# The Hyena bias in the spectrum of the filter, and a gate of one product

**Profiler page.** How to read it: one execution, slowest core, us unless ns; L and a number is a source line. 1 busy time by engine, 2 the same in 40 slices (tenths; PEclk the granted TensorE clock), 3 DMA queues, 4 the chain that set the end, 5 groups by cost and what they waited for, 6 DMA issues and landing times.

```text
span 1949.3 us, 18411 instructions
## 1 busy us (share of the span) xinstructions
PE 1709.7 (88%) x5518; PEld 962.1 (49%) x5518; DVE 1515.2 (78%) x3564; ACT 606.5 (31%) x1441; POOL 481.8 (25%) x516
## 2 busy tenths in 40 slices
PE   5999999987999987989899989979989987777786
PEld 5778467774654433333343668645544433333232
DVE  6899996787777778988887686678777778776755
ACT  2565662422222323323332111022322223322221
POOL 0000000003333433333333000023433333333331
PEclk9999999998999999899999999989999999999999
DMA  8333116779999999999999674579999999999996
GB/s 345 111 127 119 54 46 258 283 276 423 424 426 427 426 420 421 381 427 411 416 412 425 275 304 164 221 289 423 426 427 427 426 420 427 417 427 404 427 424 281
DMA packets 95171, 666.10 MB, mean 342 GB/s; under 512 B 11323, under 2 KB 13020, under 8 KB 15328
## 3 DMA queue, kind: packets, MB, share of 16 engines
q0 software_dynamic: 73728, 536.90, 66.0%
q1 hardware_dynamic: 21344, 128.03, 17.1%
HBM read 663.78 MB, written 1.11 MB: 341 GB/s over the span
## 4 chain that ended last, share of the span: by engine, by line
PE 44%; DMA 27%; DVE 19%; issue 4%; ACT 2%; PEld 1%; POOL 1%; PEldq 0%; DVEq 0%; SPq 0%; POOLq 0%; ACTq 0%
DMA expert_rows<-in_p_uv,chosen_experts 25%; PE bank L1047 21%; DVE dot_products L2225 5%; PE bank L1015 4%; PE bank L803 3%; PE bank L1157 2%; DVE conv_work_or_state L1851 2%; DVE silu_c_row_and_products L1659 2%; PE bank L847 2%; PE bank L863 1%; PE bank L874 1%; PE bank L1233 1%; PE bank L1197 1%; PE bank L1186 1%; ACT weight_diagonal L1508 1%
## 5 line engine op out<-in xcount | busy, mean ns | idle before, releaser
L1047 PE MATMUL bank<-expert_rows,weight_diagonal 128*128 128x512 f32 x2048 | 967.3, 617 | 166.6 <-ACT weight_diagonal L1508 164.1
L1270 POOL DMA_INDIRECT expert_rows<-in_p_uv,chosen_experts x512 | 481.6, 941 | 1441.2 <-PE bank L1047 784.0
L2225 DVE SCALAR_TENSOR_TENSOR dot_products<-expert_rows,bank 128x1024 f32<-128x1024 f32 x512 | 625.0, 1221 | 251.4 <-DMA expert_rows<-in_p_uv,chosen_experts 236.5
L1047 PEld LDWEIGHTS bank<-expert_rows,weight_diagonal 128*128 128x128 f32 x2048 | 383.9, 195 | 683.5 <-issue 398.4
L1508 ACT ACTIVATE weight_diagonal<-constants,expert_weights 128x128 f32<-128x128 f32 x512 | 177.8, 394 | 246.7 <-DVE expert_weights L2159 236.1
L1500 ACT ACTIVATE expert_gelu<-expert_dots 128x2 f32<-128x2 f32 x258 | 52.3, 203 | 618.3 <-DVE dot_products L2225 617.9
L803 PE MATMUL bank<-mixer_input_T_hi,weights_hi 128*128 128x512 f32 (+1 forms) x192 | 74.7, 389 | 22.1 <-DVE mixer_input_T_lo L1743 14.8
L1851 DVE SCALAR_TENSOR_TENSOR conv_work_or_state<-conv_work_or_state,channel_vectors 128x252 f32<-128x252 f32 (+1 forms) x192 | 82.5, 431 | 4.4
L1157 PE MATMUL bank<-hyena_input_T,hyena_weight_block 128*128 128x256 f32 x320 | 71.0, 380 | 3.2 <-DMA hyena_weight_block<-in_h_in_blocks 3.2
L803 PE MATMUL bank<-mixer_input_T_lo,weights_hi 128*128 128x512 f32 (+1 forms) x192 | 72.6, 378 | 0.0
L803 PE MATMUL bank<-mixer_input_T_hi,weights_lo 128*128 128x512 f32 (+1 forms) x192 | 72.4, 377 | 0.0
(11 more groups left out here) (303 smaller groups left out, 2047.7 us busy)
## 6 DMA issues: line engine op xcount, KB each, us to landing
weight_block<-in_ada_rows SPq DMA_DIRECT2D x24, 1024.0 KB, 4.8
weight_block<-in_m_in_blocks SPq DMA_DIRECT2D x20, 1024.0 KB, 4.8
hyena_weight_block<-in_ada_rows SPq DMA_DIRECT2D x16, 1024.0 KB, 6.7
hyena_weight_block<-in_h_in_blocks SPq DMA_DIRECT2D x12, 1024.0 KB, 6.9
weight_block<-in_wq_blocks SPq DMA_DIRECT2D x11, 1024.0 KB, 8.9
weight_block<-in_m_out_blocks SPq DMA_DIRECT2D x8, 1024.0 KB, 5.0
expert_rows<-in_p_uv,chosen_experts POOLq DMA_INDIRECT x512
hyena_weight_block<-in_h_out_blocks SPq DMA_DIRECT2D x4, 1024.0 KB, 7.8
```

The costliest lines, as they stand in the source:

```text
L1047: last = mm(ps[b][:, :], dg[n % DIAG][:, :], uv[slot][:, D + h * 512:D + (h + 1) * 512], start=(r == 0 and k == 0), stop=end)
L1270: pool.indirect_dma_start(uv[slot][:, :], None, A[f"p_uv{l}"], bass.IndirectOffsetOnAxis(ap=chosen[:, s_, k:k + 1], axis=0)).then_inc(uv_l ...
L2225: stt(prod[:, :], uv[slot][:, 0:D], 1.0, rows_t, ALU.mult, ALU.mult, accum_out=dots[:, s_, k + j:k + j + 1]).then_inc(sem("dots_done"), 1)
```

**Old kernel.**

| | before |
|---|---|
| time, median of 3 | 1950.01 us |
| profiled execution, span of its instructions | 1949.3 us |
| PE busy | 1709.7 us (88%) |
| DVE busy | 1515.2 us (78%) |
| ACT busy | 606.5 us (31%) |
| POOL busy | 481.8 us (25%) |
| DMA, mean over the span | 342 GB/s |
| chain that ended last: PE, DMA, DVE | 44%, 27%, 19% of the span |

**Computes.**

```python
def hyena_mixer(h, ...):
    hf = hyena_filters(L, ...)                       # rfft of the filters, (L + 1, 2, D)
    x1, x2, v = jnp.split(short_conv_centred(h @ w_in, conv_w, conv_b), 3, axis=-1)
    zz = x1 * fft_long_conv(v, hf[:, 0], fbias[0])
    zz = x2 * fft_long_conv(zz, hf[:, 1], fbias[1])
    return zz @ w_out

def fft_long_conv(u, hf, bias):
    y = irfft(rfft(u, n=2 * L) * hf[None], n=2 * L)[:, :L]
    return y + u * bias
```

**Change tried.** The rows of the bias are loaded for each piece, over all partitions, into a free part of DVE's scratch tile. Where a real part of a spectrum (0, 1, 4) has been written, one more DVE operation adds the bias to it, since a product of the signal with the bias is a constant added to the filter's spectrum. `order_gate` then multiplies the PSUM bank by the gate's rows, for two channel tiles in one operation, and writes the signal. The waits on the gate follow the bank's own count.

```diff
+    order_bias = halves(dotj[:, D // 2:D])
...
-        hyt = lnt[:, 0, :].rearrange("p (c t) -> p c t", c=2)
...
             for side in range(2):
                 sp.dma_start(w3[:, side, :, :], halves(c[:, side, h * 512:(h + 1) * 512])).then_inc(sem("filter_weights_in"), 16)
+            if m:
+                sp.wait_ge(sem("spectrum_biased"), 3 * m)
+            sp.dma_start(order_bias, A["h_bias"][0, o, h * 512:(h + 1) * 512].partition_broadcast(P).rearrange("p (r c) -> p r c", r=2)).then_inc(sem("order_bias_in"), 16)
             if o == 0:
                 sp.dma_start(delta, A["decay_rates"][h * 512:(h + 1) * 512]...).then_inc(sem("decay_rates_in"), 16)
...
                 else:
-                    pe.wait_ge(sem("order_done"), 2 * (j + 1))
+                    wait_read(pe, ("inv", 0, j))
...
-                if t == 0:
-                    pe.wait_ge(sem("order_done"), 8 + k + 1)
+                if t == 0 and k % 2 == 0:
+                    wait_read(pe, ("inv", 1, k // 2))
...
-                tt(halves(spectrum(o, i, slice(h * 512, (h + 1) * 512))), halves(ps[b]), rsn, ALU.mult).then_inc(read[b], 1)
+                part = halves(spectrum(o, i, slice(h * 512, (h + 1) * 512)))
+                tt(part, halves(ps[b]), rsn, ALU.mult).then_inc(read[b], 1)
+                if i in (0, 1, 4):
+                    dve.wait_ge(sem("order_bias_in"), 16 * (m + 1))
+                    wait_read(dve, ("hspec", m, i))
+                    tt(part, part, order_bias, ALU.add).then_inc(sem("spectrum_biased"), 1)
...
             for c2 in (2 * h, 2 * h + 1):
-                if o + c2:
-                    dve.wait_ge(sem("order_done"), 8 * o + 2 * c2)
                 b = wait_full(dve, ("inv", o, c2))
-                for c in range(2):
-                    ct = 2 * c2 + c
-                    v = hv[:, ct, :]
-                    last = stt(hyt[:, c, :], v, vec[:, V_HB + 8 * o + ct:V_HB + 8 * o + ct + 1], ps[b][:, c * T:(c + 1) * T], ALU.mult, ALU.add)
-                    if c == 0:
-                        k = step(last)
-                last.then_inc(read[b], 1)
-                after(k)
-                wait_read(dve, ("inv", o, c2))
-                for c in range(2):
-                    ct = 2 * c2 + c
-                    tt(hv[:, ct, :], hyt[:, c, :], hx[:, 8 * o + ct, :], ALU.mult).then_inc(sem("order_done"), 1)
+                tt(hv[:, 2 * c2:2 * c2 + 2, :], ps[b].rearrange("p (c t) -> p c t", c=2), hx[:, 8 * o + 2 * c2:8 * o + 2 * c2 + 2, :],
+                   ALU.mult).then_inc(read[b], 1)
```

More of the change, by code:

```diff
@@ L2463 @@
     given["filter_constants"] = np.ascontiguousarray(np.concatenate([given["hyena_constants"][:, 0:H_INV], given["hyena_constants"][:, H_WS:H_COLS]], axis=1))
-    for name in ("m_conv_w", "m_conv_b", "m_norm_w", "h_conv_w", "h_conv_b", "h_bias", "ada_b", "lag_times",
+    for name in ("m_conv_w", "m_conv_b", "m_norm_w", "h_conv_w", "h_conv_b", "ada_b", "lag_times",
                  "ada_w", "p_wq", "m_w_in", "m_w_out", "h_w_in", "h_w_out"):
```

**Estimate beforehand.** The prediction took full DMA queues (428 GB/s) to bound the first expert layer, PE its end and the Hyena stage. Loads +1.3 us and gate -0.2 us gave +1.1 us, so 1951.1 us, between 1947.8 and 1954.6.

**After the run.** The edit cost 0.9% of the run time.

| | before | changed |
|---|---|---|
| median time | 1950.3 us (4 runs) | 1967.87 us (4 runs, 1964.18 to 1974.55) |
| ratio to the kernel before | | 1.009, 95% interval 1.0071 to 1.0109 |
| span of the profiled execution | 1949.3 us | 1965.2 us |
| PE, DVE busy | 1709.7, 1515.2 us | 1715.5, 1515.7 us |
| first dot product of the second expert layer | 1301.19 us | 1316.87 us |

What follows compares the result with a forecast made beforehand.

Steps and rivals of the forecast that it cites:

- the term for the loads: First expert layer: four new bias loads, 0.61 us each on full queues, 2.4 us in all, counted as 1.3 us.
- The price by bytes: First expert layer: each bias load of 0.26 MB costs 0.61 us at 428 GB/s.
- the rival named in the prediction for a clearly slower kernel: First expert layer: adds on DVE, 92% busy, hold up combining and gather slots; 1955 us; slower by over 0.2%: 0.14.
- DVE would lag and catch up without the queues running dry: First expert layer: twelve adds, 8.2 us of DVE work, 2.1 us per filter piece over about 25 us, leave queues fed.
- The Hyena stage: Hyena stage: DVE's gate work falls from 13 to 5.5 us, but PE sets the pace, so 0.2 us is gained.
- the end of the layer: End of first expert layer: PE, working 20 of 20 us, finishes last, so part of the loads' 2.4 us disappears.
- the 0.2 us of the prediction: Hyena stage, before the last inverse transform: bank released at about 1245.4 instead of 1245.57, so 0.2 us gained.
- the terms that were counted: Whole kernel: +1.3 us for the bias loads and -0.2 us for the gate, +1.1 us together.

**Why the prediction was wrong.**

The prediction was 1951.1 us, range 1947.8 to 1954.6, with a chance of 0.14 for slower by over 0.2%; the changed kernel took 1967.87 us (ratio 1.009), and 1963.26 us when repeated (ratio 1.0063).

**The main cause is the place of the decay rates' load in the queue of loads, which the prediction did not look at.** The change puts a wait on the biased spectra, and the bias load behind it, ahead of the second half's decay rates in SyncE's order. The load of the decay rates is asked for at 938.97 us and not at 881.11, lands 12.02 us later, and ACT, which has it ahead of the rest of its work, waits 11.50 us for it in front of the next experts' weights. PE has no weights to combine with for 13.25 us, no slot comes free, and the next gather waits 16.10 us. The gathers then lose 11.0 us at 428 GB/s. With the load of the decay rates put back ahead of the wait, and everything else of the change kept, the kernel took 1956.16 us (ratio 1.0018, 1.0002 to 1.0035), so by the ratios, each to the kernel before beside it, 9 to 14 us of the loss of 12 to 18 us hang on this order. The kernel before, with its decay rates delayed by a wait alone, took 1956.61 us against 1950.44 (ratio 1.003, 1.0009 to 1.0051).

**The step that failed is the term for the loads: they were priced by their bytes, and their place in the queue was put at nothing.** The prediction took 4 bias loads of 0.61 us on full queues and counted 1.3 us for the first expert layer; it gave no price to the wait that the change puts in front of them, nor to what stands behind. Both count. With the bias loads swapped behind the decay rates, and the wait kept, the decay rates landed after 9.65 us, ACT waited 8.75 us and the kernel took 1959.85 us (ratio 1.004). With the bias load ahead of them, as in the changed kernel, they landed after 12.02 us (12.40 when repeated), ACT waited 11.50 us (11.9), and the repeated kernel took 1963.26 us (ratio 1.0063). So by ACT's wait the late request is the larger part, 8.75 of 11.50 to 11.9 us, and the bias load in front the smaller; the intervals of the two times overlap, and how the loss in time divides between them is not settled. The price by bytes is not contradicted: with the order put back it is part of a loss of 0.2%.

**The adds on DVE, the rival named in the prediction for a clearly slower kernel (1955 us, by holding up the combining), were not the cause.** The combining was held up, and the gathers' slots with it, but by ACT. In a stretch with three of the adds the gathers kept 428 GB/s, with DVE at 23.77 of 25 us. Cutting the adds to two columns, with the loads in their old order, changed 1956.16 to 1953.58 us, within what the intervals leave open. The prediction's step that DVE would lag and catch up without the queues running dry held for the adds in that stretch; for the stage it was wrong, as the gathers fell to 228 GB/s in the 15 us from 955 us on, behind ACT's wait.

**The Hyena stage came as forecast, and the end of the layer as far as it shows.** The prediction let part of the loss disappear at the end of the layer, where PE has no pause. PE again worked 20 of 20 us there. With the order put back, the profiled execution gave 2.1 us back between the middle of step 13 and the second layer, so PE's backlog may have swallowed some of the delay, but single executions scatter too much to show it. The gate as one product a bank (two in 1.28 us) shortened PE's only wait on it from 1.80 to 1.62 us, the 0.2 us of the prediction; DVE's 7 us less of gate work brought no more than that, as PE had no other wait on the gate.

Nearer to the forecast is what the change costs with the order put back: 3.5 us by the ratio (0.4 to 6.8), where 1.1 us were forecast. The median itself, 1956.16 us, is still above the range's end of 1954.6, and where these microseconds go is open; the adds are a candidate. So the terms that were counted may be too small by some microseconds, and the one that was missing, 9 to 14 us, was about ten times their sum.

**What to carry to other kernels.**

In a queue that issues in order, a new wait delays every load behind it, also those that have nothing to do with it. Put a new load with a late wait behind the loads that need no wait, and when reading a diff, ask of each new wait what stands behind it on the same engine, and who waits for that. A small load that an engine waits for is then priced by its landing under load, not by its bytes: here 0.26 MB are 0.6 us by the gathers' rate of 428 GB/s, an estimate, but they landed after 9.65 to 12.4 us, and ACT waited 8.0 to 11.9 us for them.

**What the runs showed of the hardware.**

The late load of the decay rates, 0.26 MB, asked for from SyncE while GpSimd's gathers kept the DMA engines full at 428 GB/s, landed after 9.65 us (in two kernels), and after 11.95 to 12.40 us behind another load of its size (in three); 9.65 us at 428 GB/s are 4.1 MB, about four gathers of 1.05 MB. So its own queue brought it no quick way past the gathers. The time is not the same for every load of this size: by the semaphore events in the trace of the changed kernel, the bias load directly ahead of it, asked for at 938.59 us, had landed after 7.04 us, and the first half's decay rates, behind two loads of filter weights and a bias load, took 18.5 us. Why the decay rates alone need more than the bias is open. The Trainium skill, "DMA: Bandwidth & Descriptors", section "Issuing engines are not separate DMA queues", says that loads from the various engines run on the same 16 DMA engines and interleave; the traces agree, with the 9.65 us above. The Trainium skill adds, on the same page in the section "Queues, rings and completion order", that a DMA engine takes whole packets of several descriptors from one queue before it turns to the next; no run here separates that from plain order of arrival.

PE's pause had a price of its own. In the stretch in which PE worked 1.75 of 15 us, the granted clock was 0.68 of 2.4 GHz on average, and it was 0.86 in the stretch behind. Shorter stretches of the changed kernel (PE, PEld, DVE, ACT, POOL busy, clock, DMA share, GB/s) show the two levels: PE stops in the first of them, the clock is at 0.50 of full, which is 1.2 GHz, in the third, and it is still there when PE works again; in the last, with PE busy, it is back at 0.98.

```profile
941.00:944.00 3.00, 0.35 (x1) 0.00 (x0) 1.33 (x7) 0.00 (x0) 0.94 (x1) 1.00 1.02 424
944.00:947.00 3.00, 0.00 (x0) 0.00 (x0) 0.00 (x0) 0.00 (x0) 0.00 (x0) 0.75 1.02 423
947.00:950.00 3.00, 0.00 (x0) 0.00 (x0) 0.00 (x0) 0.00 (x0) 0.00 (x0) 0.50 1.02 423
...
956.00:959.00 3.00, 3.00 (x4) 1.01 (x3) 2.83 (x11) 0.90 (x3) 0.34 (x1) 0.50 0.00 0
959.00:962.00 3.00, 3.00 (x8) 1.11 (x6) 2.93 (x7) 0.90 (x3) 1.54 (x2) 0.98 0.57 164
```

The kernel before falls too, though less: 0.89 in its stretch from 952 to 967 us. The first eight combining products after the pause took 5.94 us, where eight such products take 3.70 us in the kernel before at full clock:

```profile
938.49 3.70 PE L1047 MATMUL bank<-expert_rows,weight_diagonal 128*128 128x512 f32 x8 [1.66 <-ACT weight_diagonal L1508]
```
